# Prompt attention scores as 64-row matmul pairs instead of stacked 128-row matmuls

**Profile.** The page is one execution under the profiler, slowest core; times in us unless marked ns, Lnnn a source line. Parts: engine busy times, 40 slices in busy tenths (PEclk is TensorE's granted clock), DMA queues, the critical chain, the costliest instruction groups (busy, mean ns, idle before and its releaser), DMA issues. The chain is left out here.

```text
span 3090.6 us, 45931 instructions
## 1 busy us (share of the span) xinstructions
PE 2962.6 (96%) x17416; PEld 2488.1 (81%) x17416; DVE 1583.8 (51%) x2678; ACT 1268.7 (41%) x2236; POOL 128.1 (4%) x171
## 2 busy tenths in 40 slices
PE   7999999999989999899999999979999999888998
PEld 5888888889967888788888888869999999855786
DVE  2355555464542111343443433358888888644654
ACT  3444344342221000343333433247777777633331
POOL 0000000000000000000000000010000000021220
PEclk8999999999999999999999999989999999999999
DMA  7333433442434322355655555662444444399442
GB/s 223 132 132 140 140 121 114 150 138 103 166 103 150 109 88 81 138 189 171 214 171 175 184 168 171 194 158 55 107 103 104 110 106 100 119 418 410 155 171 102
DMA packets 272278, 470.06 MB, mean 152 GB/s; under 512 B 23817, under 2 KB 124665, under 8 KB 266073
## 3 DMA queue, kind: packets, MB, share of 16 engines
q1 hardware_dynamic: 270049, 467.47, 46.7%
q0 software_dynamic: 2048, 0.14, 0.0%
HBM read 356.93 MB, written 111.34 MB: 152 GB/s over the span
## 5 line engine op out<-in xcount | busy, mean ns | idle before, releaser
L1718 ACT ACTIVATE attn_scores<-attn_scores,attn_lowest 128x1024 f32<-128x1024 f32 (+15 forms) x256 | 306.9, 1203 | 12.5 <-DVE attn_lowest L1771 12.5
L1771 DVE CUSTOM_DVE_ANT_0 attn_scores<-attn_s,region_early 128x1024 f32<-128x1024 f32 (+7 forms) x256 | 216.7, 856 | 107.8 <-POOL region_early L1624 37.9
L205 PE MATMUL pool_acc<-pool_odd_x_hi,pool_wh 128*128 128x512 f32 (+1 forms) x640 | 223.2, 349 | 0.0
L206 PE MATMUL pool_acc<-pool_odd_x_lo,pool_wh 128*128 128x512 f32 (+1 forms) x640 | 222.9, 348 | 0.0
L207 PE MATMUL pool_acc<-pool_odd_x_hi,pool_wl 128*128 128x512 f32 (+1 forms) x640 | 222.9, 348 | 0.0
L205 PE MATMUL outa_acc<-outa_w_hi,outa_g_hi 128*128 128x512 f32 x512 | 202.2, 395 | 18.1 <-DVE outa_w_lo L998 13.9
L207 PE MATMUL outa_acc<-outa_w_hi,outa_g_lo 128*128 128x512 f32 x512 | 201.0, 392 | 0.0
L206 PE MATMUL outa_acc<-outa_w_lo,outa_g_hi 128*128 128x512 f32 x512 | 200.9, 392 | 0.0
L205 PE MATMUL pool_acc<-even_x,pool_wh 128*128 128x512 f32 x512 | 200.1, 391 | 0.0
L206 PE MATMUL pool_acc<-even_x,pool_wh 128*128 128x512 f32 x512 | 199.3, 389 | 0.0
L207 PE MATMUL pool_acc<-even_x,pool_wl 128*128 128x512 f32 x512 | 199.2, 389 | 0.0
(11 more groups left out here) (273 smaller groups left out, 6666.9 us busy)
## 6 DMA issues: line engine op xcount, KB each, us to landing
pool_wz<-in_w_in_a SPq DMA_DIRECT2D x18, 2048.0 KB, 8.2
pool_wu<-w_mix SPq DMA_DIRECT2D x16, 2048.0 KB, 7.8
region_early<-in_w_kv SPq DMA_DIRECT2D x16, 2048.0 KB, 9.5
region_early<-in_w_in_b SPq DMA_DIRECT2D x16, 2048.0 KB, 9.0
hold_kq<-in_cache_k SPq DMA_DIRECT2D x64, 512.0 KB, 9.7
region_early<-in_cache_v SPq DMA_DIRECT2D x64, 512.0 KB, 9.6
region_early<-gatedT SPq DMA_DIRECT2D x16, 1024.0 KB, 5.4
gatedT<-pool_gates SPq DMA_DIRECT2D x48, 256.0 KB, 2.1
```

The source lines that it names most:

```text
L205: pe.matmul(out, ah, bh, start=first, stop=False)
L206: pe.matmul(out, ah, bl, start=False, stop=False)
L1718: act.activation(part, part, ACT.Exp, scale=-1.0, bias=low[s][:, x:x + 1], accum_out=sums[s][:, i:i + 1]).then_inc(expd, 1)
L1771: dve.tensor_tensor_reduce(sc[s][:, c, a0:a0 + n], s_ps[idx % 2][:, 0:n], bias[h % 2][:, b0:b0 + n], -SCALE, low[s][:, x - 2:x - 1] if x > ...
```

**Starting point.**

| what | value |
|---|---|
| time, median of 3 runs | 3091.64 us (3091.41 to 3091.92) |
| the profiled execution's own time | 3092.95 us |
| its span in the profile | 3090.6 us |
| mean granted TensorE clock | 0.983 |
| TensorE busy, share of the span | 2962.6 us, 96% |
| VectorE busy | 1583.8 us, 51% |
| ScalarE busy | 1268.7 us, 41% |
| first and last start of a score matmul | 2034.0 and 2673.0 us |

**Task.**

```python
sc = jnp.einsum('bqhcd,bkhcd->bhcqk', qi, kf) * SCALE          # c: two maps, d: 64
sc = sc - slopes[:, None, None, None] * dist
sc = jnp.where(dist >= 0, sc, -jnp.inf)
p = jax.nn.softmax(sc, axis=-1)
a = p[:, :, 0] - lam * p[:, :, 1]
return jnp.einsum('bhqk,bkhv->bqhv', a, vf)
```

**Patch.** Keys and queries are stored as four tiles of 128 rows (high and low keys, high and low queries), with map 0 in rows 0 to 63 and map 1 in rows 64 to 127. The scores of one group of up to 512 keys take three products for each map (high keys with high queries, low keys with high queries, high keys with low queries; low with low is dropped), as matmuls over 64 rows that alternate between the maps. The two maps go to the two banks of one PSUM buffer. A unit has five groups of both maps in place of six chunks of one map, and `reduce` makes ten operations of up to 512 keys. The order of scores among turns and applies changes, and the loads of keys and queries for a head are four of 128 rows in place of six of 64 rows and two maps; the first head needs no further query loads at the start of the stage.

```diff
-    NX, NG = 6, 5
+    NG = 5
+    NX = 2 * NG
...
-        kk = [head0.kk, m.sb("k_hi_lo", [P, 2, S], F32R)]
-        qx = [head0.qx, m.sb("q_lo_hi", [P, 2, S], F32R)]
-        qs = [m.sb(f"q_hi_lo{i}", [P, 2, S], F32R) for i in range(2)]
+        kq = [head0.kq, m.sb("kq", [P, 4, S], F32R)]
...
-        s_ps = [m.ps(f"s{i}", [P, CH]) for i in range(2)]
+        s_ps = [m.ps(f"s{i}", [P, 2, QUAD * P]) for i in range(2)]
...
-            near, far = blocks_of(0)
-            for n in (4, 5):
-                load_kq(0, n, slice(near * P, (far + 1) * P), begin_in)
-            for n in (4, 5):
-                load_kq(0, n, slice(0, near * P), kq_in[0])
-                load_kq(0, n, slice((far + 1) * P, S), kq_in[0])
             load_v(0)
-            for n in range(6):
-                load_kq(1, n, slice(0, S), kq_in[1])
+            for n in range(4):
+                load_kq(1, n)
...
                 if idx >= 2:
-                    pe.wait_ge(reduced, idx - 1)
-                out = s_ps[idx % 2]
+                    pe.wait_ge(reduced, 2 * idx - 2)
                 q = slice(qb * P, (qb + 1) * P)
-                for o in range(0, n, 512):
-                    w = min(512, n - o)
-                    keys = kk[a][:, c, k0 + o:k0 + o + w]
-                    pe.matmul(out[:, o:o + w], qx[a][:, c, q], keys, start=True, stop=False)
-                    last = pe.matmul(out[:, o:o + w], qs[a][:, c, q], keys, start=False, stop=True)
-                last.then_inc(scored, 1)
+                keys = slice(kbs[0] * P, (kbs[-1] + 1) * P)
+                n = len(kbs) * P
+                for step, (kn, qn) in enumerate(((0, 2), (1, 2), (0, 3))):
+                    for c in range(2):
+                        part = slice(c * HD, (c + 1) * HD)
+                        last = pe.matmul(s_ps[idx % 2][:, c, 0:n], kq[a][part, qn, q], kq[a][part, kn, keys],
+                                         start=step == 0, stop=step == 2)
+                        if step == 2:
+                            last.then_inc(scored, 1)
...
                 turn(u - 2, 0)
                 turn(u - 2, 1)
                 score(u, 0)
+                score(u, 1)
                 turn(u - 2, 2)
-                score(u, 1)
                 apply(u - 2, 0)
+                turn(u - 2, 3)
                 score(u, 2)
-                turn(u - 2, 3)
-                score(u, 3)
                 apply(u - 2, 1)
                 turn(u - 2, 4)
+                score(u, 3)
                 apply(u - 2, 2)
+                apply(u - 2, 3)
                 score(u, 4)
-                apply(u - 2, 3)
-                score(u, 5)
                 apply(u - 2, 4)
...
-                dve.wait_ge(scored, idx + 1)
-                dve.sem_inc(passed, 1)
-                dve.tensor_tensor_reduce(sc[s][:, c, a0:a0 + n], s_ps[idx % 2][:, 0:n], bias[h % 2][:, b0:b0 + n], -SCALE,
-                                         low[s][:, x - 2:x - 1] if x >= 4 else -BIG, ALU.add, ALU.min,
-                                         low[s][:, x:x + 1]).then_inc(reduced, 1)
+                for c in range(2):
+                    x = 2 * g + c
+                    if kbs[0]:
+                        dve.wait_ge(reduced, u * NX + x - 1)
+                    dve.wait_ge(scored, u * NX + x + 1)
+                    dve.sem_inc(passed, 1)
+                    dve.tensor_tensor_reduce(sc[s][:, c, a0:a0 + n], s_ps[idx % 2][:, c, 0:n], bias[h % 2][:, b0:b0 + n], -SCALE,
+                                             low[s][:, x - 2:x - 1] if kbs[0] else -BIG, ALU.add, ALU.min,
+                                             low[s][:, x:x + 1]).then_inc(reduced, 1)
```

More of the change, by code:

```diff
@@ L1427 @@
 QUAD = 4
+HEAD_PARTS = ("kT_hi", "kT_lo", "qT_hi", "qT_lo")
 class FirstHead:
@@ L1435, in __init__ @@
         self.m = Memory(nc, ctx, "head0")
-        self.kk = tile[:, 0:2 * S].rearrange("p (c s) -> p c s", c=2)
-        self.qx = tile[:, 2 * S:4 * S].rearrange("p (c s) -> p c s", c=2)
+        self.kq = tile[:, :].rearrange("p (x s) -> p x s", x=4)
         self.sem = self.m.sem("in")
     def first_loads(self, sp):
[L1441 to L1445, removed]
+        for n, name in enumerate(HEAD_PARTS):
+            sp.dma_start(f32(self.kq[:, n, :]), self.D[name][0:P, :]).then_inc(self.sem, 16)
 class FirstPages:
@@ L1485, in attention @@
     NU = H * NP
-    NX, NG = 6, 5
+    NG = 5
+    NX = 2 * NG
     NSC, NAT = 3, 4
-    FIRST_KQ = 64
     def blocks_of(u):
@@ L1498, in span @@
         return (slice(0, (j + 1) * P), slice((j + 1) * P, (NB + 1) * P))[r]
[L1500 to L1506, removed]
     def group(u, g):
@@ L1514, in group, with last_of @@
         return r, range(g * QUAD, min((g + 1) * QUAD, n)), n
+    def last_of(u, r, c):
+        return 2 * (NG if r else groups_before_end(u, 0)) - 2 + c
     def groups_before_end(u, r):
@@ L1539, in attention @@
         coef = [m.sb(f"coef{i}", [P, 2]) for i in range(NSC)]
-        s_ps = [m.ps(f"s{i}", [P, CH]) for i in range(2)]
+        s_ps = [m.ps(f"s{i}", [P, 2, QUAD * P]) for i in range(2)]
         t_ps = [m.ps(f"t{i}", [P, QUAD, P]) for i in range(2)]
         o_ps = [m.ps(f"o{i}", [P, QUAD * P])[:, 0:VD] for i in range(2)]
-        begin_in = m.sem("begin_in")
         kq_in = [m.sem(f"kq_in{i}") for i in range(2)]
@@ L1553, in _, with load_kq @@
         def _(sp):
[L1554 to L1561, removed]
+            def load_kq(h, n):
+                sp.dma_start(f32(kq[h % 2][:, n, :]), D[HEAD_PARTS[n]][h * P:(h + 1) * P, :]).then_inc(kq_in[h % 2], 16)
             def load_v(h):
@@ L1592, in _ @@
                         sp.wait_ge(scored, h * NP * NX)
-                    if n < 6:
-                        load_kq(h + 1, n, slice(0, S), kq_in[(h + 1) % 2])
+                    if n < 4:
+                        load_kq(h + 1, n)
                     elif n == 6:
@@ L1635, in _, with score @@
         def _(pe):
-            def score(u, x):
+            def score(u, g):
                 if u >= NU:
@@ L1640, in score @@
                 a = h % 2
-                r, c, k0, n = chunk(u, x)
+                r, kbs, _ = group(u, g)
                 qb = blocks_of(u)[r]
-                idx = u * NX + x
-                if u == 0 and x == 0:
+                idx = u * NG + g
+                if u == 0 and g == 0:
                     pe.wait_ge(head0.sem, 64)
[L1646 to L1650, removed]
+                elif u % NP == 0 and g == 0:
+                    pe.wait_ge(kq_in[a], 64 * (h // 2) + (64 if a else 0))
                 if idx >= 2:
-                    pe.wait_ge(reduced, idx - 1)
-                out = s_ps[idx % 2]
+                    pe.wait_ge(reduced, 2 * idx - 2)
                 q = slice(qb * P, (qb + 1) * P)
-                for o in range(0, n, 512):
-                    w = min(512, n - o)
-                    keys = kk[a][:, c, k0 + o:k0 + o + w]
-                    pe.matmul(out[:, o:o + w], qx[a][:, c, q], keys, start=True, stop=False)
-                    last = pe.matmul(out[:, o:o + w], qs[a][:, c, q], keys, start=False, stop=True)
-                last.then_inc(scored, 1)
+                keys = slice(kbs[0] * P, (kbs[-1] + 1) * P)
[7 more added lines that the diff above has]
+                            last.then_inc(scored, 1)
             def turn(u, g):
@@ L1714, in exp @@
                 s, r, c = u % NSC, i // 2, i % 2
-                x = i + 2 * r
+                x = last_of(u, r, c)
                 act.wait_ge(reduced, u * NX + x + 1)
@@ L1753, in _, with reduce @@
         def _(dve):
-            def reduce(u, x):
+            def reduce(u, g):
                 if u >= NU:
@@ L1757, in reduce @@
                 s, h = u % NSC, u // NP
-                r, c, k0, n = chunk(u, x)
+                r, kbs, _ = group(u, g)
                 qb = blocks_of(u)[r]
-                idx = u * NX + x
-                if x == 0 and u >= NSC:
+                idx = u * NG + g
+                if g == 0 and u >= NSC:
                     dve.wait_ge(turned, (u - NSC + 1) * NG)
-                if x == 0 and u % NP == 0:
+                if g == 0 and u % NP == 0:
                     dve.wait_ge(bias_ok, h + 1)
-                if x >= 4:
-                    dve.wait_ge(reduced, idx - 1)
+                k0, n = kbs[0] * P, len(kbs) * P
                 b0 = S - (qb + 1) * P + k0
                 a0 = span(u, r).start + k0
-                dve.wait_ge(scored, idx + 1)
-                dve.sem_inc(passed, 1)
-                dve.tensor_tensor_reduce(sc[s][:, c, a0:a0 + n], s_ps[idx % 2][:, 0:n], bias[h % 2][:, b0:b0 + n], -SCALE,
-                                         low[s][:, x - 2:x - 1] if x >= 4 else -BIG, ALU.add, ALU.min,
-                                         low[s][:, x:x + 1]).then_inc(reduced, 1)
+                for c in range(2):
[7 more added lines that the diff above has]
+                                             low[s][:, x:x + 1]).then_inc(reduced, 1)
```

(1 more changed line is left out.)

**Predicted.** TensorE was taken to bound the prompt's attention; 61 us less there, perhaps 10 us given back, then VectorE as the limit, left about 25 us less in the stage: 3067 us predicted, between 3038 and 3112.

**Outcome.** The edit cost 1.3% of the run time.

| kernel | median, us | range, us |
|---|---|---|
| before | 3091.78 | 3091.41 to 3094.72 |
| after | 3133.65 | 3130.51 to 3137.15 |

The change makes the kernel slower: the ratio of after to before is 1.0134, with a 95% interval of 1.0116 to 1.0151. The profiled execution of after took 3130.51 us, its span is 3128.7 us, at a mean granted clock of 0.983 as before.

The account below looks back on a forecast made before the run.

Parts of the forecast that it names:

- TensorE is the limit of the stage, and VectorE has room: Prompt's attention, about 605 us: TensorE busy 79.2 of 80 us, VectorE 69.9, so VectorE has about 76 us of slack.
- The row halves overlap, so that six matmuls cost three widths: Score matmuls in the prompt's attention: both row halves run at the same time, an assumption, so six matmuls cost three widths.
- More weight loads and narrow groups give back perhaps 10 us: TensorE in the prompt's attention: more weight loads and narrow groups return perhaps 10 us of the 61 us saved.
- the 61 us saved on TensorE: Prompt's attention: three widths in place of four for each group take a quarter of 245 us, 61 us, off TensorE.
- VectorE becomes the next limit, so that only about 25 us of 61 are gained: Prompt's attention: added reduces raise VectorE's demand from about 529 to 567 to 588 us; stage ends about 25 us sooner.
- The strongest way to the other side, no overlap of the halves, with 3214 us: Attention scores: six widths replace four, half of 245 us more, about 3214 us; slower by over 0.2% had chance 0.20.

**Why the prediction was wrong.**

The main cause, shown: TensorE loses 0.34 to 0.39 us each time that it goes from 128-row matmuls to 64-row matmuls and back, and the new scores, which stand among 128-row transposes and applies, make it do so four times in each of 62 of the 64 units. Part of that stands in time in which TensorE would have waited for VectorE, so less than the full price shows in the total. With nothing altered but the rows, from 64 to 128, in a form with three score matmuls for each group, the kernel took 3071.61 us in place of 3122.49, 50.9 us less; with a fifth round trip in each of the 62 units the changed kernel took 1.0211 of the time before in place of 1.0134, 24 us more.

**TensorE is the limit of the stage, and VectorE has room: right.** Before the change TensorE was busy 79.2 of 80 us and VectorE 69.9. One size was off: the stage was taken as 605 us, 9.4 us a unit, but the first and the last score matmul start 639 us apart, 10.0 us a unit.

**The row halves overlap, so that six matmuls cost three widths: right.** The two matmuls of a pair start mostly 3 to 4 ns apart, and in a block the third pair follows the second by 0.231 us in the median, as one matmul of 512 columns followed another before. The Trainium skill, page "TensorE: Matmul & The Clock Gate", section "Part 3: Packing small matmuls — row/col tiling", gives starts about 4 ns apart for matmuls in separate row groups; this trace agrees.

**"More weight loads and narrow groups give back perhaps 10 us": this is the step that failed.** It was the only term that stood against the 61 us saved on TensorE, and it held nothing for the change of rows: what was given back had been looked for inside the blocks of scores, and it lies at their borders. From the last 128-row matmul to the first 64-row one it takes 0.20 us in place of 0.03, behind the block 0.32 us in place of 0.23, and the second apply then follows by 0.21 us in place of 0.11. Against the same order with three 128-row matmuls, the distances between matmul starts in the whole stage sum to 43.0 us more ahead of blocks, 22.2 us more behind them and 18.8 us more between applies: 84 us, where the quarter of the streaming that was to be saved was 61 us. Inside the blocks and between transposes they sum to 25 us less, as TensorE waits less, and the 59 us that are left are what the span is longer than that kernel's. The Trainium skill, page "TensorEngine Tiling (Array Packing)", section "Key Properties", says that a change of the tiling mode, and not just of the tile, drains TensorE; the trace is in line with it, with 0.12 us or 0.17 us of idle weight loads ahead of each block of 64 rows and about 0.37 us ahead of most of the 128-row loads behind it. That the gap is a drain is not shown by itself.

**VectorE becomes the next limit, so that only about 25 us of 61 are gained: near in size, but for a kernel without the borders.** With three 128-row matmuls for each group VectorE was busy 76 of 80 us and the kernel took 0.9946 of the time before, 18 us less (11 to 23 by the interval). Two errors in VectorE's demand nearly cancel here. Over the same 59 of the 64 units it was busy 513.8 us before and 541.9 us in that kernel, 28 us more, which is some 30 us for 64 units where 38 to 59 had been added; but its demand before was 557 us for 64 units and not the 529 taken, as the stage is longer than it was taken to be. The regrouping into ten reduces by itself, with four 128-row matmuls, cost 0.3%, about 9 us. So even with free borders the change would have brought some 18 us, an estimate from that kernel, which has half as many score matmuls. In the change itself VectorE's load is hidden: its busy share stayed at about 69.5 of 80 us.

**The strongest way to the other side, no overlap of the halves, with 3214 us: not what happened.** The way that did happen, a cost of the change of rows, was not among the rivals. In this stage nothing before the change showed it, since all of its matmuls had 128 rows. But other stages of the kernel before do change the shape of their matmuls, and their rows in its profile show the same cost. Here 128-row matmuls of 512 columns go over to 32-row transposes (the fourth line is their weight load, with the idle time ahead of it), and further down the weights' columns go from 128 to 32 with the rows left at 128:

```profile
681.63 0.39 PE L206 MATMUL pool_acc<-even_x,pool_wh 128*128 128x512 f32 x1
681.86 0.39 PE L207 MATMUL pool_acc<-even_x,pool_wl 128*128 128x512 f32 x1
682.18 0.68 PE L177 MATMUL pool_turn<-all_ident,pool_x 32*128 32x32 f32 x8
682.17 0.57 PEld L177 LDWEIGHTS pool_turn<-all_ident,pool_x 32*128 32x128 f32 x8 [0.35 <-issue]
...
902.76 0.39 PE L206 MATMUL outa_acc<-outa_w_lo,outa_g_hi 128*128 128x512 f32 x1
902.99 0.39 PE L207 MATMUL outa_acc<-outa_w_hi,outa_g_lo 128*128 128x512 f32 x1
903.30 1.07 PE L1031 MATMUL outa_sample_acc<-region_early,outa_g_sample 128*32 128x256 f32 x16
```

Both times the next matmul starts 0.32 us after one of 512 columns, where 0.23 us is the pace of such matmuls before it: the 0.09 us that the attention stage now pays behind each block. That part of the cost could have been priced from these rows.

The steps from one measured kernel to the next, as shares of the time before: regrouping +0.30%, a quarter less streaming -0.84% (cut short by VectorE), 64 rows among 128 +1.60%, two halves in place of one +0.28% (inside the uncertainty). Being differences along one chain, they add up to the measured +1.34% whatever their causes.

Fewer borders did not help by themselves: with the scores of two more groups put together, three round trips in a unit, the kernel took 1.0131 of the time before. VectorE then waited 38.0 us for scores in a stretch where it had waited 10.2. That two score buffers don't allow scores in larger bunches is the likely reason and is not shown; a third buffer was not tried.

**What to carry to other kernels.**

Row halves give the full factor of two while they last, but price the borders too: here a round trip among 128-row matmuls costs 0.34 to 0.39 us, 1.5 to 1.7 widths of 512 columns, so a block of three pairs, which saves one width of 0.23 us, loses. Such matmuls want long blocks, or neighbours of the same row count; whether more buffers make long blocks pay was not tried here. Look in the profile of the kernel before for a place where the matmuls already change shape, in any stage, and read the price there. When TensorE is the limit by a small margin, look first at how much the next engine leaves: here VectorE would have let through only some 18 us of a saving of 61.

**What the runs showed of the hardware that was not expected.**

- The cost does not need the pair. Three matmuls over rows 0 to 63, with nothing in the other half, have the same gaps in the weight loads, mostly 0.17 us ahead and about 0.37 us behind, as the pairs. It comes in pieces: 0.17 us more ahead of the block, 0.02 us in its first step, 0.09 us behind it, and another 0.10 us ahead of the second 128-row apply.
- Not every change of the row count costs, and a change of columns can. In the kernel before, a 128-row matmul starts 0.028 us after one of 120 rows (44.94 and 44.97 us), as between two of 128 rows. Where only the columns go from 128 to 32, the step is 0.32 us in place of 0.23.
- Within a block, 64-row and 128-row matmuls of 512 columns go at the same pace, 0.23 us.
- The loss is barely seen in TensorE's busy time (77.9 to 78.5 of 80 us, 79.2 before), since the latency of the last matmul covers the gap. The busy time of the weight loads (61 in place of 72.5 us) and their waits with no releaser show it.
